# U and the Toeplitz kernels stored in the order of the next stage, and products of the identity at the head of four stages

## The diff under test

The scratch tensor `s_uc` (U) goes from (step, channel, chunk) to (tile, step, channel in group, group, chunk), and `s_kernels` from one padded row for each channel and group to the eight shifted copies that the Toeplitz matrix consists of. The host orders the columns of the U weights by channel in group, so that U leaves the projection in the new order. The loads become one DMA for each part. The shifted copies take 15 stores on GpSimd's queue in place of 2. Chunk states, modulation and the first scan steps start two units later. `keep_awake` multiplies the identity by itself into a bank of PSUM that is overwritten later, at the head of four stages and once inside one of them.

```diff
+def keep_awake(nc, bank, ident, n):
+
+    for _ in range(n):
+        nc.tensor.matmul(bank, ident[:, :], ident[:, :], start=True, stop=True)
...
-    TURN_FROM, KERNELS_FROM, STATES_FROM = FIRST + 10, FIRST + 15, FIRST + 20
-    SCAN_FROM, SCAN_STOP, SCAN_ON = FIRST + 29, FIRST + 33, FIRST + 42
-    MOD_FROM = FIRST + 28
+    TURN_FROM, KERNELS_FROM, STATES_FROM = FIRST + 10, FIRST + 15, FIRST + 22
+    SCAN_FROM, SCAN_STOP, SCAN_ON = FIRST + 31, FIRST + 33, FIRST + 42
+    MOD_FROM = FIRST + 30
+    TG = G1 // SC
+    K_STORES = 2 * T8 - 1
...
-                for j in range(T8):
-                    sp.dma_start(uc[j * H1:(j + 1) * H1, u % 2, :, :],
-                                 d["s_uc"][j, 4 * u * H1:4 * (u + 1) * H1, :].rearrange("(g h) c -> h g c", h=H1)).then_inc(uc_in[u % 2], 16)
+                gs = slice(u % 2 * 4, u % 2 * 4 + 4)
+                sp.dma_start(uc[:, u % 2, :, :], d["s_uc"][u // 2, :, :, gs, :].rearrange("j h g c -> (j h) g c")).then_inc(uc_in[u % 2], 16)
...
-                sp.wait_ge(k_stored, 32)
-                for j in range(T8):
-                    at = (T8 - 1 - j) * H1
-                    sp.dma_start(toeplitz[j * H1:(j + 1) * H1, :, :], kernel_rows[:, :, at:at + P]).then_inc(s5_in, 16)
+                sp.wait_ge(k_stored, 16 * K_STORES)
+                sp.dma_start(toeplitz, kernel_rows.rearrange("j h g l -> (j h) g l")).then_inc(s5_in, 16)
                 sp.wait_ge(mod_stored, 16 * 2 * AT_ONCE * ROUNDS)
                 sp.wait_ge(scanned, 1)
-                for j in range(T8):
-                    sp.dma_start(uc_all[j * H1:(j + 1) * H1, :, :], d["s_uc"][j, :, :].rearrange("(g h) c -> h g c", h=H1)).then_inc(s5_in, 16)
-                sp.wait_ge(s5_in, 32 * T8)
+                for t in range(SC):
+                    gs = slice(t * TG, (t + 1) * TG)
+                    sp.dma_start(uc_all[:, gs, :], d["s_uc"][t].rearrange("j h g c -> (j h) g c")).then_inc(s5_in, 16)
+                sp.wait_ge(s5_in, 16 * (SC + 1))
...
-                    pool.dma_start(d["s_uc"][:, t * P:(t + 1) * P, n * CB:(n + 1) * CB].rearrange("j p c -> p j c"),
+                    pool.dma_start(d["s_uc"][t, :, :, :, n * CB:(n + 1) * CB].rearrange("j h g c -> (h g) j c"),
                                    out[:, s % OUTS, :].rearrange("p (j c) -> p j c", j=T8)).then_inc(out_stored[s % OUTS], 16)
...
-            pad = (T8 - 1) * H1
-            pool.wait_ge(pad_set, 1)
-            pool.dma_start(kernel_rows[:, :, 0:pad], over(zeros[:, None, :], (H1, G1, pad))).then_inc(k_stored, 16)
...
+                if s == TURN_FROM:
+                    pool.wait_ge(pad_set, 1)
+                    for j in range(1, T8):
+                        pool.dma_start(kernel_rows[j, :, :, 0:j * H1], over(zeros[:, None, 0:j * H1], (H1, G1, j * H1))).then_inc(k_stored, 16)
                 if s == KERNELS_FROM + 3:
                     pool.wait_ge(k_through, 1)
-                    pool.dma_start(kernel_rows[:, :, pad:], kp).then_inc(k_stored, 16)
+                    for j in range(T8):
+                        pool.dma_start(kernel_rows[j, :, :, j * H1:], kp[:, :, 0:P - j * H1]).then_inc(k_stored, 16)
...
 (s5_outputs)
+            keep_awake(nc, ps[0][:, 0, :], ident, 40)
             products(0)
...
 (s5_gate_and_output_rows)
+            keep_awake(nc, ps[0][:, 0:P], ident, 16)
             conv_part(0)
...
 (normed_rows_and_projections)
+            keep_awake(nc, psu[0][:, 0:P], ident, 44)
             turn(0)
             for t in range(CH):
                 if t + 1 < CH:
                     turn(t + 1)
+                if t == 0:
+                    keep_awake(nc, psu[0][:, 0:P], ident, 24)
...
 (carried_states)
+            keep_awake(nc, pst[:, 0, :], ident, 16)
             turn(0)
...
-    "s_uc": (T8, SSM_W, NC8), ... "s_kernels": (H1, G1, 7 * H1 + P), "s_x2": (L, D),
+    "s_uc": (SSM_W // P, T8, H1, P // H1, NC8), ... "s_kernels": (T8, H1, G1, P), "s_x2": (L, D),
...
-    return w[0].reshape(KD, P, -1, P).transpose(2, 1, 0, 3)
+    tiles = w[0].reshape(KD, P, -1, P).transpose(2, 1, 0, 3)
+    if w.shape[-1] != 2 * SSM_W + 4 * CW:
+        return tiles
+
+    by_channel = tiles[:SSM_W // P].reshape(-1, P, KD, P // H1, H1).swapaxes(3, 4).reshape(-1, P, KD, P)
+    return np.concatenate([by_channel, tiles[SSM_W // P:]])
```

More of the change, by code:

```diff
@@ L429, in _ @@
                     load_uc(1)
-                if 20 <= b < 26:
-                    load_uc(b - 18)
-                if b == 27:
+                if 22 <= b < 28:
+                    load_uc(b - 20)
+                if b == 29:
                     load_ada(0)
@@ L490, in chunk_states @@
                 if r % 2 == 0:
-                    pe.wait_ge(uc_in[u % 2], 16 * T8 * (u // 2 + 1))
+                    pe.wait_ge(uc_in[u % 2], 16 * (u // 2 + 1))
                 for ri in range(2):
@@ L650, in keep_states @@
                 if r == 0:
-                    act.wait_ge(k_stored, 32)
+                    act.wait_ge(k_stored, 16 * K_STORES)
                 act.wait_ge(made, r + 1)
@@ L1094, in _ @@
                 pool.wait_ge(y_stored[o], 16 * (len(conv_units) // 2))
-            pool.wait_ge(k_stored, 32)
+            pool.wait_ge(k_stored, 16 * K_STORES)
             pool.wait_ge(mod_stored, 16 * 2 * AT_ONCE * ROUNDS)
@@ L1257, in _, with s5_gate_and_output_rows @@
                 last.then_inc(q_los, 1)
-def s5_gate_and_output_rows(nc, yt, w_glu, b_glu, silu_z, y_conv, w_out, x_rows, gain, x2, row_index, row_index_in):
+def s5_gate_and_output_rows(nc, yt, w_glu, b_glu, silu_z, y_conv, w_out, x_rows, gain, x2, row_index, row_index_in, ident):
     KS, KC2 = SSM_W // P, CW // P
@@ L2973, in program @@
             s5_gate_and_output_rows(nc, yt, d["w_glu"][0], d["b_glu"][0], d["s_z1"], d["s_y1"][SSM_W // P:], d["w_out"][0], d["x"][0],
-                                    d["final_norm_gain"], d["s_x2"], row_index, d["row_index"])
+                                    d["final_norm_gain"], d["s_x2"], row_index, d["row_index"], ident)
         mod, modc = (lambda i: d["s_mod"][0, i * D:(i + 1) * D]), (lambda i: d["s_mod"][1, i * D:(i + 1) * D])
@@ L3008 @@
     "s_mod": (2, 6 * D),
-    "s_uc": (T8, SSM_W, NC8), "s_z1": (SSM_W // P, P, L), "s_y1": (KD, P, L), "s_kernels": (H1, G1, 7 * H1 + P), "s_x2": (L, D),
+    "s_uc": (SSM_W // P, T8, H1, P // H1, NC8), "s_z1": (SSM_W // P, P, L), "s_y1": (KD, P, L), "s_kernels": (T8, H1, G1, P), "s_x2": (L, D),
     "s_z2": (SW // P, P, OWN), "s_xbc": (P, LT // P, XT_, P), "s_decay_rows": (OWN_CH, 2 * HEADS, P),
```

## What the kernel has to compute

```python
def first_block(x, ...):        # shapes: x (1, 2048, 1024)
    h = rmsnorm(x, norm_gain) @ w_in          # columns: u, z (512 each), four of 512 for the convolution
    y1 = s5_mixer(u, ...)                     # 32 groups of 16 channels, 64 states each
    y2 = short_conv_mixer(...)                # 3 taps
    x = x + concat(y1 * silu(z), y2 * silu(z2)) @ w_out
    return rmsnorm(x, final_norm_gain)

def s5_mixer(u, ...):
    s_t = a * s_{t-1} + b u_t                 # complex, by group
    y = Re(c s) + d * u
    y = gelu(y)
    return y * sigmoid(y @ w_glu + b_glu)

def second_block(x, c, ctx, ...):             # modulated SSD mixer, Fourier mixer, feed forward
    ...
```

## Where the time went without the edit

| what | us |
|---|---|
| median of 3 runs (lowest, highest) | 1809.48 (1791.87, 1812.4) |
| profiled execution's own time | 1804.83 |
| its span, slowest core (core 1) | 1803.1 |
| spans of the 8 cores | 1768.3 to 1803.1 |
| PE busy in the span | 1596.9 (89%) |
| DVE busy | 1033.4 (57%) |
| ACT busy | 584.0 (32%) |
| POOL busy | 274.7 (15%) |
| mean granted TensorE clock, slowest core | 0.929 |

### Profiler output for the unedited kernel

How to read it: one execution, slowest core, us unless ns; L and a number is a source line. 1 busy time by engine, 2 the same in 40 slices (tenths; PEclk the granted TensorE clock), 3 DMA queues, 4 the chain that set the end, 5 groups by cost and what they waited for, 6 DMA issues and landing times. The chain is left out here.

```text
span 1803.1 us, 21564 instructions; the slowest of 8 cores (1768.3 to 1803.1 us)
## 1 busy us (share of the span) xinstructions
PE 1596.9 (89%) x8561; PEld 1337.3 (74%) x8561; DVE 1033.4 (57%) x1567; ACT 584.0 (32%) x876; POOL 274.7 (15%) x290
## 2 busy tenths in 40 slices
PE   4999999999999974799998498999999666679997
PEld 4888876577777764688886487888888666579996
DVE  4644532166988204645433585889999477555453
ACT  4631122112111105544332453332333243344443
POOL 0111000101010103112111352121111245000000
PEclk9988899999999996899999699999999797889998
DMA  8832115345544291253342442222332481535452
GB/s 246 262 74 85 47 48 121 87 152 179 190 171 154 47 154 21 90 180 101 110 129 82 138 138 87 75 71 72 96 100 64 135 252 59 170 126 183 176 188 93
DMA packets 109844, 223.19 MB, mean 124 GB/s; under 512 B 29160, under 2 KB 65960, under 8 KB 105392
## 3 DMA queue, kind: packets, MB, share of 16 engines
q1 hardware_dynamic: 95376, 176.65, 33.6%
q0 software_dynamic: 14368, 45.17, 8.1%
HBM read 185.63 MB, written 36.15 MB: 123 GB/s over the span
## 5 line engine op out<-in xcount | busy, mean ns | idle before, releaser
L113 PE MATMUL fc_ps<-fc_x_hi,fc_w_hi 128*128 128x512 f32 (+1 forms) x800 | 320.1, 400 | 17.8 <-DVE fc_x_lo L119 13.3
L113 PE MATMUL fc_ps<-fc_x_lo,fc_w_hi 128*128 128x512 f32 (+1 forms) x800 | 314.7, 393 | 0.0
L113 PE MATMUL fc_ps<-fc_x_hi,fc_w_lo 128*128 128x512 f32 (+1 forms) x800 | 314.6, 393 | 0.0
L2122 DVE SCALAR_TENSOR_TENSOR mc_acc<-mc_ps,mc_taps,mc_acc 128x488 f32<-128x488 f32 (+2 forms) x324 | 216.6, 669 | 16.8 <-DVEq L2127 7.2
L113 PEld LDWEIGHTS fc_ps<-fc_x_hi,fc_w_hi 128*128 128x128 f32 x800 | 157.9, 197 | 75.2 <-issue 37.0
L113 PE MATMUL mc_ps<-m_h_hi,mc_w_hi 128*128 128x512 f32 (+1 forms) x480 | 172.8, 360 | 10.7 <-DVE mc_w_lo L119 6.2
L113 PEld LDWEIGHTS fc_ps<-fc_x_hi,fc_w_lo 128*128 128x128 f32 x800 | 157.8, 197 | 30.4
L113 PEld LDWEIGHTS fc_ps<-fc_x_lo,fc_w_hi 128*128 128x128 f32 x800 | 158.1, 198 | 28.3
L113 PE MATMUL mc_ps<-m_h_lo,mc_w_hi 128*128 128x512 f32 (+1 forms) x480 | 171.8, 358 | 0.0
L113 PE MATMUL mc_ps<-m_h_hi,mc_w_lo 128*128 128x512 f32 (+1 forms) x480 | 171.5, 357 | 0.0
L113 PEld LDWEIGHTS mc_ps<-m_h_hi,mc_w_hi 128*128 128x128 f32 x480 | 92.5, 193 | 24.8 <-DVE mc_w_lo L119 6.6
(11 more groups left out here) (374 smaller groups left out, 3259.8 us busy)
## 6 DMA issues: line engine op xcount, KB each, us to landing
m_place<-in_w_ada_dram SPq DMA_DIRECT2D x24, 1024.0 KB, 7.1
m_shared<-in_w_mix_dram SPq DMA_DIRECT2D x40, 512.0 KB, 4.6
ff_wg<-in_w_gate_dram SPq DMA_DIRECT2D x22, 512.0 KB, 6.0
ff_wg<-in_w_up_dram SPq DMA_DIRECT2D x22, 512.0 KB, 6.9
ff_wd<-in_w_down_dram SPq DMA_DIRECT2D x22, 512.0 KB, 5.0
st_xc<-s_xbc SPq DMA_DIRECT2D x17, 640.0 KB, 8.5
m_x_rows<-in_w_mix_dram SPq DMA_DIRECT2D x20, 512.0 KB, 3.8
s_xbc<-mc_acc POOLq DMA_DIRECT2D x40, 256.0 KB, 2.7
```

Of the source, the lines that this page charges most:

```text
L113: mm = nc.tensor.matmul(to, left[x], right[y], start=(first and p == 0), stop=(last and p == 2))
L2122: last = nc.vector.scalar_tensor_tensor(out=to[:, :, lo:hi], in0=of[:, :, lo + k - half:hi + k - half], scalar=taps[:, t, k:k + 1], in1=to ...
```

## Expected

The prediction took TensorE's wait behind the convolution stage, set by the loads of U, as what the change shortens: 17 us there plus 3 us from identity products, 20 us off 1809.5, gives 1789 us, range 1770 to 1802.

## Measured

Run time went down by 1.1%.

The change brought about 10 us. Its timed runs have a median of 1801.91 us (1775.9 to 1949.69, 21 runs), those of the kernel before 1811.88 us (1789.74 to 1979.65, 21 runs). The ratio is 0.9893, with a 95% interval of 0.9858 to 0.9928, so the kernel is faster, by less than 2%. The times of either kernel lie in two groups, before at 1790 to 1792 and 1806 to 1817 us, after at 1776 to 1783 and 1800 to 1809 us, with a few far above them; the groups' medians are 10.5 and 7.5 us apart, and the ratio, which takes undisturbed runs alone, shows more because more of those lie in the lower group after.

What follows compares the result with a forecast made beforehand.

Steps and rivals of the forecast that it cites:

- Where the change acts: Wait behind TensorE's last convolution-stage product: its 36.03 us of idling is where the change acts; work moved inside the stage is hidden.
- What ends that wait: End of the convolution stage: eight U load issues stretch over 27.63 us, then the closing wait takes another 21.1 us.
- Work moved inside the convolution stage costs 0 to 1 us: Convolution stage: 15 kernel-row stores instead of 2 and later chunk states have slack on GpSimd, costing 0 to 1 us.
- The loads would land before TensorE ends: Convolution stage: 6 MB issued from 626 us lands by about 650 us, before TensorE's last product at about 664 us.
- longer runs in DRAM: Loads of U and kernels: runs of 8 KB and 16 KB bring 250 to 300 GB/s instead of 116 to 192.
- 16 to 17 us off the path: End of the convolution stage: it ends roughly 5 us behind TensorE's last product instead of 21 to 22 us.
- 40 identity products would fit into the wait and bring 2.5 us: S5 head: 40 products take under 10 us and buy the stage's first 5 us at clock 1.0 instead of 0.50.
- 1 us at the heads of three later stages: Three other heads with identity products: a load or split ends the wait again, so 1 us gain together.
- 17 + 3 us: Whole kernel: 17 us from the earlier stage end plus 3 us from identity products, 20 us off 1809.5.

## Afterwards

### Why the time came out as it did

The main cause: in the changed kernel each DMA that loads U writes all 128 partitions, in place of 16 neighbouring ones. U moves at 239 to 271 GB/s in place of 99 to 125, and the loads land 10 to 15 us before TensorE ends the convolution stage instead of 11 to 22 us after it. By that they no longer hold up the stores of Z, the gate, which share the DMA engines with them and whose last one ends the stage: it landed 11.6 to 22.7 us behind TensorE's last product and now lands 3.5 to 3.7 us behind it. TensorE's idle time ahead of the S5 stage falls from 25.6 to 36.7 us, depending on the core, to 12.0 to 12.2 us. With the new order alone, without identity products, the kernel took 0.994 of the time before (0.9921 to 0.996), and the stretch from the last product of the convolution stage to the last of the S5 stage fell from 79.2 to 66.7 us. With U loaded in eight pieces of 16 neighbouring partitions again, and all else as changed, that stretch was 76.9 us and the load took 43.2 us; with pieces over all 128 partitions in runs of 1 KB it was 69.0 us, as with the whole change. So of the 83.7 - 69.0 = 14.7 us that the new order gave with the identity products in both kernels, 76.9 - 69.0 = 7.9 us come from the partitions that the DMAs of U write. The other 6.8 us come from the rest of the new order; that the Toeplitz kernels load in one DMA over 128 partitions, so that U's loads are issued 0.4 us behind its start instead of 11, is the likely reason, but no run shows it by itself.

The prediction was 1789 us, 20 us below the median before, with a range of 1770 to 1802. The measured median of 1801.91 us is inside it by 0.1 us, and the gain by the medians, 10 us, is half of the forecast. The ratio of 0.9893 (some 19 us) comes near the forecast, but by luck: the S5 stretch shows 10.2 us and the median span of the cores 6.5. Point by point:

- Where the change acts: right. It said that almost only the wait between the convolution stage and the S5 stage counts. That stretch holds the whole gain, 10.2 us by the cores' medians.
- What ends that wait: only half right. It said that SyncE's closing wait for the loads of U does. In both kernels the last store of Z does: the next stage starts 7.38 us behind its landing in every core before (8.44 after), but 4.5 to 8.0 us behind the landing of U. The loads act through the stores that they hold up. On core 1 both landed within 0.5 us of each other, so the sum did not suffer.
- Work moved inside the convolution stage costs 0 to 1 us: too low. TensorE ends the stage at 644.6 us against 643.2, and at 645.6 to 646.7 us (medians of the cores) in the five other kernels with the new order, so it costs 1.4 to 3.5 us. The step from the last store's landing to the next stage took 1.06 us more as well, in every kernel with the new order; the cause is open.
- The loads would land before TensorE ends, and the stage would then end with the last store of Z, roughly 5 us behind TensorE's last product: right. They landed at 635.2 us on a core where TensorE ended at 647.5, and the last store 3.6 us behind it.
- The reason given for it, longer runs in DRAM: wrong. Runs of 8 KB in pieces of 16 neighbouring partitions moved 109 to 123 GB/s, little more than the 99 to 125 before; runs of 1 KB over 128 partitions moved 219 to 251. The profile before held a hint: with a DMA share above 1.0 at only 116 to 192 GB/s the engines are occupied without moving much. I put this down to the short runs, without asking which partitions a piece writes; the diff shows that too, `uc[j * H1:(j + 1) * H1]`.
- 16 to 17 us off the path: right for the core it was read from, too large for the kernel. Core 1 had the second longest idle time, 36.0 us, and 18.5 us remain without identity products, so 17.5 us less. By the medians the order alone gave 79.2 - 66.7 = 12.5 us, for three other cores had waited only 25.6 to 28.2 us.
- 40 identity products would fit into the wait and bring 2.5 us: wrong, the step that cost most. I took their price, 0.24 us, from transposes, of which eight show as eight matmuls. A float32 product of the same size shows as two, and 40 of them filled 11.5 us where the operands of the first real product were ready after 6.4. They cost 69.0 - 66.7 = 2.3 us. Even the 10 us that the prediction allowed them were longer than the 6.4 us which TensorE had in this stage: I compared them with the whole idle time of 36 us, most of which lies ahead of the stage's start, where they cannot run. With 14 of them, which fit, the stretch was 65.4 us, 1.3 us less than with none, where the prediction gave them 2.5. The kernel before with the products alone took 1.0031 of its time (0.9998 to 1.0065).
- 1 us at the heads of three later stages: no sign of it. Those stages are 1.0 to 1.2 us shorter without the products than with them, by medians of cores that scatter by more than that. At the gate stage TensorE fell idle again for 2.0 us after them, and the first projection waited 6.06 us after the 24 more.

So of 17 + 3 us the runs leave about 12.5 - 2.3 = 10.2. What the prediction did not see is the clock early in the run: with cores 0 and 1 at 0.81 for some 160 us, the profiled span of before is about 20 us longer for a reason outside the change, and the drop of that span, 24.6 us, overstates the gain by more than a factor of two.

### What to carry to other kernels

Let every large DMA into SBUF span all 128 partitions, and cut a large load along the free dimension, not by blocks of partitions: 16 neighbouring partitions a piece moved 99 to 125 GB/s with runs of 1 or 8 KB, 128 moved 219 to 271. When a load seems to end a wait, ask which other transfers it holds up: here it was a store on another queue whose landing the stage waited for. Before filling a wait with dummy products, measure the part of the wait that lies inside the stage, count the matmul records of one product from a row of the same kind, and stop short: at the head of the S5 stage 14 products gained 1.3 us, 40 lost 2.3. And where the slowest core sets the time, read the wait in all cores, since the longest one shrinks only to what the others have.

### What the runs showed of the hardware

- A packet of 8 KB took 309 ns in a DMA over 128 partitions, 574 to 615 ns over 16 partitions that lie 8 apart, and 808 to 1043 ns over 16 neighbouring ones (medians by core), at the same bytes and with all 16 DMA engines at work.
- While U was loaded at 99 to 125 GB/s, the last 256 KB store of Z, on another queue, took 5.2 to 12.2 us to land; with the loads out of the way it took 2.6 to 2.8 us.
- The step from the landing of the convolution stage's last store to the first instruction of the next stage is the same in all eight cores: 7.38 us in both kernels with the old order (with and without identity products), 8.44 us in all six with the new.
- A float32 product of 128 x 128 by 128 columns leaves two matmul records, a transpose of the same size one: 40 products show as x80, and the eight transposes of one tile as x8.
- The granted clock of a core can stay at 0.81 for about 160 us of unbroken TensorE work, between the two levels 1.2 and 2.4 GHz, while six other cores at the same work stay at 1.00. The kernel before showed it on cores 0 and 1 from 71 us, the new order alone on cores 2 and 3 in the feed forward stage, for 137 and 118 us, where its stretch grew from about 242 to 255 and 258 us. It did not go with the change, and what brings it on stays open.
